# A streaming encoder: w_in's columns paired by channel block, gates and taps run block by block, four w_in low parts on GpSimd

### What does this kernel compute?

```python
u = jnp.einsum('bld,de->ble', rms_norm(x, norm_g), w_in)          # 1024 -> 3 * 512
a = u[..., :512] * jax.nn.sigmoid(u[..., 512:1024])               # gates
c, new_conv = conv_group(conv_hist, a, conv_w, conv_b, ln_g, ln_b)  # 31 taps per channel, layer_norm, silu
z, new_pool = pool_group(pool_hist, u[..., 1024:], pos0, pool_w, pool_scale)
x = x + jnp.einsum('ble,ed->bld', jnp.concatenate([c, z], axis=-1), w_out)
# then a dense SwiGLU (layer 0, 1024 -> 2816 -> 1024) or 2 of 8 such experts by a router (layer 1)
```

### Which lines change?

The host permutes w_in's columns so that a0, b0 and a1, b1 stand in blocks 0 to 3 and a2, b2 and a3, b3 in blocks 8 to 11. VectorE no longer makes three of w_in's low parts; GpSimd makes four instead of one. VectorE runs the first taps of block 0 between the first two gates, completes blocks 0 and 1, and takes the third gate only after that. The prompt's convolution results go to a new place, `y_prompt`, that overlays slot 0 of `raw`; hence a new wait of SyncE: the tiles after the first two of the channel mixer are loaded only after the third low part of the mixer's rows (`c_lo`). ScalarE writes two of the four prompt blocks earlier. Some PSUM banks change. The diff, its context cut:

```diff
@@ -43,10 +43,9 @@
-WIN_TILES = [0, 2, 4, 5, 1, 3]
 WIN_SLOT = [[0, 1, 2, 3, 4, 5], [0, 1, 2, 3, 5, 4]]
 WIN_BANK = [0, 1, 6, 7] * 3
-A_BLK, B_BLK, P_BLK = [0, 1, 8, 9], [2, 3, 10, 11], [4, 5, 6, 7]
+A_BLK, B_BLK, P_BLK = [0, 2, 8, 10], [1, 3, 9, 11], [4, 5, 6, 7]
 WOUT_TILES = [2, 3, 0, 1]
@@ -59,8 +58,7 @@
 Y_BANK = [6, 4, 0]
-LN_BANK = [3, 2, 3]
-LN_ROWS = 1024
+LN_BANK = [5, 3, 2]
 LOGIT_ORDER = [0, 1, 2]
@@ -72,7 +70,6 @@
 CONV_STEPS = 2 * TAPS + NCB * TAPS
-PAIR_STEPS = CONV_STEPS - 4
@@ -159,6 +156,7 @@
+        y_prompt = place("y_prompt", NCB * SEQ, offset=at["raw"])
         prm_rows = place("prm_rows", 3 * P, offset=at["w_lo"] + 5 * TILE * 4)
@@ -240,20 +238,25 @@
+        def sample_psum(c):
+            return ps[:, 3 if c < 2 else 5, (c % 2) * P:(c % 2 + 1) * P]
+
+        def prompt_psum(c):
+            return (ps[:, 3, SEQ:2 * SEQ], ps[:, 4, 0:SEQ], ps[:, 2, 0:SEQ], ps[:, 2, SEQ:2 * SEQ])[c]
+
         def y_sb(i, c):
                 return cext(c)[:, CHIST + SEQ:CHIST + SEQ + P]
-            o = LN_ROWS + c * SEQ + (i - 1) * P
-            return ext[:, o:o + P]
+            o = c * SEQ + (i - 1) * P
+            return y_prompt[:, o:o + P]
                 return four[:, :, CHIST + SEQ:CHIST + SEQ + P]
-            four = ext[:, LN_ROWS:LN_ROWS + NCB * SEQ].rearrange("p (c t) -> p c t", t=SEQ)
-            return four[:, :, (i - 1) * P:i * P]
+            return y_prompt[:, :].rearrange("p (c t) -> p c t", t=SEQ)[:, :, (i - 1) * P:i * P]
@@ -575,7 +578,7 @@
                 w = a["w_in"][l].rearrange("(k p) n -> p k n", p=P)
-                for s, t in zip(WIN_SLOT[l], WIN_TILES):
+                for t, s in enumerate(WIN_SLOT[l]):
                     if l == 0 and s == 0:
@@ -598,6 +601,7 @@
                         sp_expert_tile(sp, MAIN[0], 0, kind)
+                sp.wait_ge(S["c_lo"], NTB * (l + 1))
                 if l == 0:
@@ -747,25 +751,25 @@
                     act.wait_ge(S["prm_ready"], 1)
-                for s in WIN_SLOT[l][2:4]:
-                    make_hi(act, s, GEN_WIN[l][s])
                 for c in range(NCB):
                                    ACT.Copy).then_inc(S["hist_ready"], 1)
+                make_hi(act, WIN_SLOT[l][2], GEN_WIN[l][WIN_SLOT[l][2]])
+
                 def sigmoid(c):
                        .then_inc(S["sig_done"], 1)
-
+                sigmoid(0)
+                make_hi(act, WIN_SLOT[l][3], GEN_WIN[l][WIN_SLOT[l][3]])
+                sigmoid(1)
                 make_hi(act, WIN_SLOT[l][4], GEN_WIN[l][WIN_SLOT[l][4]])
-                sigmoid(0)
                 make_hi(act, WIN_SLOT[l][5], GEN_WIN[l][WIN_SLOT[l][5]])
-                sigmoid(1)
@@ -835,10 +839,15 @@
+                def prompt_y(c):
+                    return act.activation(y_prompt[:, c * SEQ:(c + 1) * SEQ], prompt_psum(c), ACT.Identity, bias=bias(c))
                 act.wait_ge(S["conv_a_done"], l + 1)
+                act.wait_ge(lo_ready[WOUT_SLOT[0]], GEN_WOUT[l][0] + 1)
+                prompt_y(0)
+                prompt_y(1)
                 act.wait_ge(S["pe_conv_done"], 2 * l + 2)
                 for c in range(NCB):
-                    ins = act.activation(y_sb(0, c), ps[:, 3, c * P:(c + 1) * P], ACT.Identity, bias=bias(c))
+                    ins = act.activation(y_sb(0, c), sample_psum(c), ACT.Identity, bias=bias(c))
                 ins.then_inc(S["y_ready"], 1)
@@ -852,17 +861,8 @@
                         expert_hi(act, MAIN[0], i)
-                act.wait_ge(S["y_blk"], NTB * l + 1)
-                act.activation(ext[:, LN_ROWS:LN_ROWS + SEQ], ps[:, 4, 0:SEQ], ACT.Identity, bias=bias(0))
-
-                def prompt_y(c):
-                    o = LN_ROWS + c * SEQ
-                    src = ps[:, 5, 0:SEQ] if c == 3 else ps[:, 2, (c - 1) * SEQ:c * SEQ]
-                    return act.activation(ext[:, o:o + SEQ], src, ACT.Identity, bias=bias(c))
-                act.wait_ge(S["conv_step"], CONV_STEPS * l + PAIR_STEPS)
-                prompt_y(1)
+                act.wait_ge(S["conv_step"], CONV_STEPS * (l + 1))
                 prompt_y(2)
-                act.wait_ge(S["conv_step"], CONV_STEPS * (l + 1))
                 prompt_y(3).then_inc(S["y_ready"], 1)
@@ -1033,10 +1033,9 @@
                         if sample:
-                            o, src = streams(ps[:, 3, c * P:(c + 1) * P]), c_sample(c, j, DSEQ)
+                            o, src = streams(sample_psum(c)), c_sample(c, j, DSEQ)
                         else:
-                            o = (ps[:, 4, 0:SEQ], ps[:, 2, 0:SEQ], ps[:, 2, SEQ:2 * SEQ], ps[:, 5, 0:SEQ])[c]
-                            src = cext(c)[:, j:j + SEQ]
+                            o, src = prompt_psum(c), cext(c)[:, j:j + SEQ]
                         col = C_CW + (l * TAPS + j) * NCB + c
@@ -1215,29 +1214,26 @@
                     dve_hT(n, 2, (1,))
-                for s in WIN_SLOT[l][2:5]:
-                    make_lo(dve, s, GEN_WIN[l][s])
                 gated(l, 0)
+                dve.wait_ge(S["gated"], 4 * l + 1)
+                dve.wait_ge(S["hist_ready"], 2 * NCB * (l + 1))
+                conv(l, (0, True, 0, 10), (0, False, 0, 10))
                 gated(l, 1)
-
                 dve.wait_ge(S["gated"], 4 * l + 2)
-                dve.wait_ge(S["hist_ready"], 2 * NCB * (l + 1))
-                conv(l, (0, True, 0, TAPS), (1, True, 0, TAPS), (0, False, 0, TAPS))
+                conv(l, (0, True, 10, TAPS), (0, False, 10, TAPS))
+                conv(l, (1, True, 0, TAPS), (1, False, 0, TAPS))
                 dve.wait_ge(S["conv_step"], steps[0])
                 dve.sem_inc(S["conv_a_done"], 1)
-
-                dve.wait_ge(S["st_copied"], NST * l + 2)
-                conv(l, (1, False, 0, 3))
                 gated(l, 2)
                 dve.wait_ge(S["gated"], 4 * l + 3)
-                conv(l, (1, False, 3, 7), (2, False, 0, 4))
+                dve.wait_ge(S["st_copied"], NST * l + 2)
+                conv(l, (2, False, 0, 4))
                 gated(l, 3)
                 dve.wait_ge(S["gated"], 4 * l + 4)
-                dve.wait_ge(S["st_copied"], NST * l + NPST)
-                three = lambda t, n: conv(l, (1, False, 7 + t, 7 + t + n), (2, False, 4 + t, 4 + t + n), (3, False, t, t + n))
-                three(0, 14)
+                two = lambda t, n: conv(l, (2, False, 4 + t, 4 + t + n), (3, False, t, t + n))
+                two(0, 19)
                 moments(l, 0)
-                three(14, 1)
+                two(19, 2)
                 shift(l, 0)
@@ -1246,10 +1242,9 @@
                                              op1=ALU.subtract).then_inc(S["z_lo"], 1)
-                three(15, 3)
+                two(21, 3)
                 c_low(l, 0)
-                three(18, 6)
-                conv(l, (2, False, 28, TAPS), (3, False, 24, 27))
+                two(24, 3)
                 conv(l, (3, False, 27, TAPS))
@@ -1769,10 +1764,10 @@
-                    if j in (4, 5):
-                        pe.wait_ge(S["gated"], 4 * l + j - 3)
-                    if j in (6, 7):
-                        pe.wait_ge(S["sig_done"], 4 * l + j - 5)
+                    if l == 0 and j == 2:
+                        pe.wait_ge(S["prm_ready"], 1)
+                    if j in (4, 6):
+                        pe.wait_ge(S["gated"], 4 * l + j // 2 - 1)
                     if j >= 8:
@@ -1784,12 +1779,10 @@
                         turn_prm()
-                    if j == 1:
+                    if j == 0:
                             pe.wait_ge(S["x_added"], 12)
-                        else:
-                            pe.wait_ge(S["prm_ready"], 1)
                         pe.wait_ge(S["hist_loaded"], 32 * (l + 1))
@@ -1813,7 +1806,7 @@
                         pe.wait_ge(S["diag_ready"], (2 * l + i) * TAPS + j + 1)
-                        ins = pe.matmul(streams(ps[:, 3, c * P:(c + 1) * P]), diag[i][:, j * P:(j + 1) * P],
+                        ins = pe.matmul(streams(sample_psum(c)), diag[i][:, j * P:(j + 1) * P],
                                         c_sample(c, j, DSEQ), start=j == 0, stop=j == TAPS - 1)
@@ -1847,7 +1840,6 @@
                 pe.wait_ge(S["hist_ready"], 2 * NCB * (l + 1))
-                pe.wait_ge(S["conv_a_done"], l + 1)
                 conv_samples(0)
@@ -1866,7 +1858,7 @@
                     for _ in range(n):
-                        pe.matmul(ps[:, 4, 256:512], w[:, 0:P], w, start=True, stop=True)
+                        pe.matmul(ps[:, 3, 0:256], w[:, 0:P], w, start=True, stop=True)
                 mix(0)
@@ -1989,8 +1981,10 @@
                     .then_inc(S["ext_zeroed"], 1)
-                pool.wait_ge(S["prm_ready"], 1)
-                make_lo(pool, WIN_SLOT[l][5], GEN_WIN[l][WIN_SLOT[l][5]])
+                for s in WIN_SLOT[l][2:]:
+                    if l == 0 and s == 5:
+                        pool.wait_ge(S["prm_ready"], 1)
+                    make_lo(pool, s, GEN_WIN[l][s])
                 for s in range(2):
@@ -2127,6 +2121,13 @@
```

(8 more changed lines are left out.)

### What does the profiler show before the change?

The page is one execution under the profiler, slowest core; times in us unless marked ns, Lnnn a source line. Parts: engine busy times, 40 slices in busy tenths (PEclk is TensorE's granted clock), DMA queues, the critical chain, the costliest instruction groups (busy, mean ns, idle before and its releaser), DMA issues.

```text
span 1310.8 us, 15792 instructions
## 1 busy us (share of the span) xinstructions
PE 1282.5 (98%) x6218; PEld 1083.0 (83%) x6219; DVE 1002.6 (76%) x1054; ACT 805.0 (61%) x822; POOL 154.5 (12%) x173
## 2 busy tenths in 40 slices
PE   7999999999999999999999999999999999999996
PEld 7997888888888997887788888888888888888885
DVE  5997533333336798789988889889888888888895
ACT  6583433322234575568777777777777777777772
POOL 1581200000001474310000000000000000000120
PEclk9999999999999999999999999999999999999998
DMA  9335796334242125599999999999999999999991
GB/s 306 116 115 185 293 410 211 128 128 128 97 140 76 66 68 203 177 404 389 392 396 388 393 396 386 376 392 384 389 370 387 392 364 394 385 369 376 392 388 55
DMA packets 180704, 373.73 MB, mean 285 GB/s; under 512 B 7172, under 2 KB 60868, under 8 KB 180630
## 3 DMA queue, kind: packets, MB, share of 16 engines
q1 hardware_dynamic: 169062, 336.31, 70.5%
q0 software_dynamic: 9344, 34.26, 6.8%
q10 hardware_dynamic: 2224, 2.18, 0.5%
HBM read 345.89 MB, written 26.82 MB: 284 GB/s over the span
## 4 chain that ended last, share of the span: by engine, by line
PE 91%; DVE 4%; DMA 3%; ACT 2%; issue 1%; SPq 0%; ACTq 0%; DVEq 0%
PE ps L356 28%; PE ps L358 28%; PE ps L357 28%; PE ps L1816 2%; DVE w_lo L333 2%; PE ps L1615 1%; DMA raw<-in_moe_w_down 1%; DMA raw<-in_moe_w_gate 1%; ACT w_hi L685 1%; PE ps L1496 1%; PE ps L1566 1%; DMA ext<-in_norm_mix 0%; PE ps L1762 0%; PE ps L1647 0%; PE ps L1523 0%
## 5 line engine op out<-in xcount | busy, mean ns | idle before, releaser
L333 DVE TENSOR_TENSOR w_lo<-raw,w_hi 128x2048 fp32r<-128x2048 f32 x306 | 698.9, 2290 | 129.7 <-ACT w_hi L685 75.4
L685 ACT ACTIVATE w_hi<-raw 128x2048 fp32r<-128x2048 f32 x264 | 505.9, 1918 | 146.1 <-PE ps L358 126.9
L356 PE MATMUL ps<-w_hi,xT_hi 128*128 128x512 f32 x704 | 279.8, 397 | 0.5 <-DVE xT_lo L1127 0.5
L358 PE MATMUL ps<-w_hi,xT_lo 128*128 128x512 f32 x704 | 274.9, 390 | 0.0
L357 PE MATMUL ps<-w_lo,xT_hi 128*128 128x512 f32 x704 | 274.2, 389 | 0.0
L358 PEld LDWEIGHTS ps<-w_hi,xT_lo 128*128 128x128 f32 x704 | 132.1, 188 | 28.7
L356 PEld LDWEIGHTS ps<-w_hi,xT_hi 128*128 128x128 f32 x704 | 132.2, 188 | 26.5 <-DVE xT_lo L1127 0.7
L357 PEld LDWEIGHTS ps<-w_lo,xT_hi 128*128 128x128 f32 x704 | 132.4, 188 | 26.1
L356 PE MATMUL ps<-w_hi,a_hi 128*128 128x512 f32 x360 | 141.5, 393 | 0.0
L358 PE MATMUL ps<-w_hi,a_lo 128*128 128x512 f32 x360 | 140.3, 390 | 0.0
L357 PE MATMUL ps<-w_lo,a_hi 128*128 128x512 f32 x360 | 140.1, 389 | 0.0
(11 more groups left out here) (209 smaller groups left out, 1495.3 us busy)
## 6 DMA issues: line engine op xcount, KB each, us to landing
raw<-in_moe_w_down SPq DMA_DIRECT2D x88, 1024.0 KB, 8.2
raw<-in_moe_w_gate SPq DMA_DIRECT2D x80, 1024.0 KB, 8.2
raw<-in_moe_w_up SPq DMA_DIRECT2D x80, 1024.0 KB, 8.2
x_rows<-ext POOLq DMA_DIRECT2D x6, 2048.0 KB, 25.4
raw<-in_w_in SPq DMA_DIRECT2D x11, 1024.0 KB, 7.6
raw<-in_dense_w_gate SPq DMA_DIRECT2D x11, 1024.0 KB, 5.5
raw<-in_dense_w_up SPq DMA_DIRECT2D x11, 1024.0 KB, 5.3
raw<-in_dense_w_down SPq DMA_DIRECT2D x11, 1024.0 KB, 5.8
```

The costliest lines, as they stand in the source:

```text
L333: dve.tensor_tensor(slot(w_lo, s), slot(raw, s), slot(w_hi, s).bitcast(F32), ALU.subtract)\
L356: pe.matmul(out, lh, rh, start=start, stop=False)
L358: return pe.matmul(out, ll, rh, start=False, stop=stop)
L685: act.activation(slot(w_hi, s), slot(raw, s), ACT.Copy).then_inc(hi_ready[s], 1)
```

### How long did it take before?

| what | value |
|---|---|
| median of 3 runs | 1315.68 us (1314.94 to 1316.39) |
| the profiled execution, its span | 1310.8 us |
| PE, DVE, ACT, POOL busy | 98%, 76%, 61%, 12% |
| granted TensorE clock, share of full speed, from 10 to 1200 us | 1.00 |
| 411-418 us: PE busy | 6.32 of 7.00 us |
| 418-470 us (w_in of layer 1): PE, DVE busy | 52.00, 41.35 of 52.00 us |
| 470-486 us (taps on PE, layer 1): PE busy | 16.00 of 16.00 us |
| 486-493, 493-510, 510-544 us (w_out, router): PE busy | 5.91 of 7.00, 16.64 of 17.00, 32.70 of 34.00 us |
| 565-600 us (first experts): PE busy, DMA | 34.00 of 35.00 us, 398 GB/s |
| issue of the loads of the experts' first four tiles (g0, g1, then u0, u1) | at 486.93 and 487.93 us |
| a 1 MB tile from issue to landing, median (dense w_up, moe w_up) | 5.3, 8.2 us |

### What was expected?

The prediction took TensorE to bound the kernel where the change acts. Its terms, -3.3 for removed waits, +3 for gate stalls and +4 for the late load, gave about +4 us: 1319.5 us expected, between 1313 and 1325.

### What happened to the run time?

The kernel now needs 0.67% more time.

The changed kernel takes 1324.29 us (median of 4 runs, 1319.24 to 1324.92) against 1315.31 us of the kernel before: the ratio is 1.0067, with a 95% interval of 1.0047 to 1.0087. It is slower by about 8.8 us (0.0067 of 1315.31). The profiled execution has a span of 1323.0 us against 1310.8. A span is some 2 us under the time of its execution (1323.0 of 1324.92), so the one profiled before took about 1312.8 us and was quicker than its median; differences between these two traces come out some 3 us larger than between the medians.

What follows compares the result with a forecast made beforehand.

Steps and rivals of the forecast that it cites:

- TensorE was not waiting for the low parts: Through w_in and its taps: TensorE is busy without a gap, so low parts moved from VectorE to GpSimd free nothing it awaited.
- The removed wait: Before the prompt rows are turned: the wait of about 1.6 us per layer should vanish, at most about 3.3 us.
- The taps ahead of the third gate: VectorE's 124 taps of blocks 0 and 1 end near 472 us, TensorE wants the gate at 470.46: up to 2 us per layer.
- -3.3 + 3: Terms of the sum: -3.3 us for the removed waits in all, +3 us for the stalls at the third gate.
- The late load: u0's load waits for the last c_lo; the add slides from 527.20 to about 531, router and first expert products too: some 4 us, once.
- little is given back: Behind the late load: the weight stream is close to TensorE's pace, so little of the delay is recovered.

### Why was the prediction right in its direction and short in its size?

The forecast was 1319.5 us, slower by about 4 us, in a range of 1313 to 1325; measured were 1324.29 us, slower by 8.8 to 9.0. The direction and its mechanism held; one term was mis-sized. The measured time lies only 0.7 us inside the upper edge of the range, and a part of it comes from the granted clock, which the forecast did not count.

The main cause is the late load of one expert tile in layer 1. The prompt's convolution results were put over a slot of weights, so SyncE loads u0 only behind the last low part of the mixer's rows, at 524 in place of 488 us; u0's low part stands ahead of an add in VectorE's order, and TensorE waits 3.5 us for that add, then runs at the lower clock (one product takes 0.43 us in place of 0.23). With the results stored elsewhere and the load early again, the kernel took 1314.83 us, a ratio of 1.0015 to the kernel before in place of 1.0067. With that wait of SyncE as the only change, the kernel before rose to 1.0054 of its time.

- TensorE was not waiting for the low parts, so moving them frees nothing: right. Before, TensorE was busy in 52.00 of 52.00 us of layer 1's w_in. VectorE's busy time fell from 1002.6 to 989.5 us, and in layer 1 it stood idle for 9.36 us before the first gate.
- The removed wait, about 1.6 us per layer for ScalarE to write four prompt blocks: the wait itself went, but 0.7 us for the normalized prompt rows came in its place, as these hang on VectorE's moments. From the end of w_out's first rows to the turning back of the last prompt rows, 8.83 us (509.68 to 518.51) became 7.73 us in the kernel without the late load (512.75 to 520.48): a gain of 1.1, not 1.65.
- The taps ahead of the third gate, which would end "near 472 us", with "a stall of up to 2 us per layer": right. The gate came at 472.21 us in layer 1 and TensorE waited 1.5 us in each layer. With the gate moved ahead of the last ten taps of the channel block before it this wait went, but the time did not fall (a ratio of 1.0066): TensorE waited 2.2 us instead for the normalized sample rows, and its clock fell behind that.
- These two together were put at about zero (-3.3 + 3); in the kernel without the late load they, with whatever else is left of the change, cost 2.0 us. There the first work of layer 0's dense channel mixer is 1.0 us late (141.27 against 140.25), and layer 1 adds another 1.0 (first expert product at 547.54 against 545.55, of which 1.0 was there when layer 1's w_in began, 418.65 against 417.65). In each layer the gate's 1.5 less the 1.1 gained leaves 0.4, and 0.4 more that the forecast did not count is a fourth tap of VectorE between the moments and the shift of the normalization, 1.57 against 1.18 us; the last 0.2 is TensorE's first run of sample taps, 7.30 against 7.06.
- The late load, "some 4 us, once": this term was mis-sized. The chain was told right: load, rounding, low part, add. The add ran at 531.47 us with the wait alone, where 531 was forecast. But the price stopped at the delay. Behind the stall the granted clock was 0.54 over 12 us, where it had been 1.00, and from the transposes of the second row block to the first expert product 23.26 us passed in place of 17.03. With TensorE kept busy by 32 unused transposes during the same stall, that way took 17.53 us, the clock stayed at 1.00, and the ratio was 1.0043. So the term is about 6.8 us by the ratios, 0.52% of the time: some 3.7 of it the stall, near the 4 forecast, and some 3.2 the clock. In the profiled executions it is more: the first expert product comes at 557.37 us with the late load and at 547.54 without it, 9.8 us apart, 5.7 of them the clock's. The clock's part differs between executions, so its size stays rough.
- That "little is given back" by the weight stream: right. From the first expert product to the end there are 765.3 us before (545.55 to 1310.8) and 765.6 after (557.37 to 1323.0).
- In layer 0 the same wait of SyncE costs nothing that can be seen: the dense mixer's work begins at 141.35 us with it and at 141.27 without, and layer 1's w_in at 418.75 and 418.65.

### What carries over to other kernels?

Before a buffer is laid over a slot of a weight ring, ask which tile comes next into that slot, and what stands behind that tile's conversion in the order of each engine: here a tile needed by no product for more than 20 us held up an add that the router needed at once. Price a stall of TensorE with what follows it: the delay, and then the work that runs at the lower clock until it recovers. And taking work from an engine that is off the critical path pays only if what it does next can start sooner; here VectorE stood 9.36 us waiting for its first gate, and 20 more taps were put ahead of the moments of the sample rows, on which TensorE's next work hung.

### What did the runs show of the hardware?

After the same wait of 3.5 us the lower clock lasted for very different times: the products at 0.43 us fill about 4 us in the profile of the kernel before with SyncE's wait as its only change, and about 13 us (534 to 547) in that of the changed kernel. The changed kernel's four runs, 1324.92, 1323.77, 1319.24 and 1324.81 us, had a mean granted clock of 0.992, 0.993, 0.995 and 0.992: the quickest is the one that lost the least clock. What sets the length stays open. The shorter waits of this mixer, 1.5 us and less in the changed kernel, left the clock at 1.00. With the third gate moved earlier, a wait of 2.2 us was followed by products at 0.43 us as well, and by a granted clock of 0.83 from 491 to 501 us, where the changed kernel has 1.00.
